# A layer of attention, convolution and feed-forward: LayerNorm by thirds, five cache buffers, gated loads, a last block in four tiles

**Profile.** One profiled execution on the slowest core, in us unless ns is written; L12 is line 12 of the kernel. 1 busy time (PEld: TensorE's weight loads), 2 busy tenths in 40 slices (PEclk: granted clock), 3 DMA queues, 4 the chain that ended last, 5 costly groups with the idle time before them and its releaser, 6 DMA issues.

```text
span 1646.2 us, 28992 instructions; the slowest of 8 cores (1632.8 to 1646.2 us)
## 1 busy us (share of the span) xinstructions
PE 1545.1 (94%) x10962; PEld 1043.7 (63%) x10996; DVE 777.9 (47%) x1080; ACT 484.0 (29%) x1035; POOL 210.3 (13%) x311
## 2 busy tenths in 40 slices
PE   3899999999787899999999999999999999999974
PEld 2566557887555666656666666666666666665554
DVE  0599999898543447561403304204023032041776
ACT  0011222423564633373031140230320311402356
POOL 2000000000011133511000000000000000000432
PEclk9999999999988999999999999999999999999997
DMA  9696673456289963999644444444444444442023
GB/s 141 102 154 117 134 163 94 118 103 135 32 126 154 160 137 87 195 167 168 116 77 78 77 75 73 73 76 77 78 77 78 76 74 70 78 77 39 1 103 105
DMA packets 83625, 167.29 MB, mean 102 GB/s; under 512 B 23792, under 2 KB 51856, under 8 KB 82976
## 3 DMA queue, kind: packets, MB, share of 16 engines
q0 software_dynamic: 47504, 114.54, 44.0%
q1 hardware_dynamic: 35984, 50.89, 12.0%
HBM read 258.67 MB, written 38.06 MB: 180 GB/s over the span
## 4 chain that ended last, share of the span: by engine, by line
PE 86%; DMA 6%; ACT 3%; issue 2%; DVE 1%; POOL 1%; DVEq 0%; ACTq 0%; POOLq 0%; SPq 0%
PE psb L324 81%; DMA sb<-cvP 3%; DMA sb<-winP 3%; DMA sb<-xTP 1%; ACT sb L988 1%; ACT sb L603 1%; PE psb L768 1%; PE psb L737 1%; POOL sb L947 1%; PE psb L775 1%; PE psb L743 1%; PE psb L781 1%; POOL sb L120 0%; PE psb L954 0%; PE psb L697 0%
## 5 line engine op out<-in xcount | busy, mean ns | idle before, releaser
L324 PE MATMUL psb<-sb,sb 128*128 128x344 bf16 (+6 forms) x9682 | 1404.9, 308 | 10.4 <-DMA sb<-winP 4.4
L324 PEld LDWEIGHTS psb<-sb,sb 128*128 128x128 bf16 x9696 | 946.8, 98 | 469.9 <-issue 15.3
L1091 DVE TENSOR_TENSOR sb<-psb,sb 128x344 f32<-128x344 f32 (+3 forms) x288 | 148.4, 516 | 468.0 <-PE psb L324 467.6
L349 DVE SCALAR_TENSOR_TENSOR sb<-sb,sb,sb 128x1062 f32<-128x1062 bf16 x240 | 299.8, 1317 | 1.0
L1068 ACT ACTIVATE sb<-psb 128x344 f32<-128x344 f32 (+3 forms) x192 | 87.4, 455 | 619.3 <-PE psb L324 619.3
L947 POOL TENSOR_TENSOR sb<-sb,sb 128x344 f32<-128x344 f32 (+3 forms) x90 | 89.9, 999 | 161.9 <-ACT sb L945 158.7
L1070 ACT ACTIVATE sb<-sb 128x344 bf16<-128x344 f32 (+3 forms) x192 | 94.1, 490 | 17.7 <-ACT sb L1068 0.2
L120 POOL DMA_DIRECT2D sb<-wdnP x64 | 34.1, 533 | 362.4 <-PE psb L324 362.4
L120 POOL DMA_DIRECT2D sb<-wupP x64 | 34.2, 534 | 361.7 <-PE psb L324 361.7
L975 DVE TENSOR_TENSOR sb<-sb,sb 128x1376 f32<-128x1376 f32 (+3 forms) x48 | 75.8, 1643 | 0.0
L945 ACT ACTIVATE sb<-sb 128x344 f32<-128x344 f32 (+3 forms) x90 | 43.6, 486 | 99.9 <-DVE sb L1025 76.6
(11 more groups left out here) (89 smaller groups left out, 551.7 us busy)
## 6 DMA issues: line engine op xcount, KB each, us to landing
sb<-wupP POOLq DMA_DIRECT2D x64, 512.0 KB, 5.2
sb<-wdnP POOLq DMA_DIRECT2D x64, 512.0 KB, 5.1
sb<-winP POOLq DMA_DIRECT2D x38, 512.0 KB, 10.3
sb<-xTP SPq DMA_DIRECT2D x24, 344.0 KB, 8.1
sb<-woutP POOLq DMA_DIRECT2D x16, 512.0 KB, 14.1
ks<-ck SPq DMA_DIRECT2D x8, 1020.0 KB, 16.5
vs<-cv SPq DMA_DIRECT2D x8, 1020.0 KB, 21.7
sb<-xo POOLq DMA_DIRECT2D x8, 532.0 KB, 25.3
```

Of the source, the lines that this page charges most:

```text
L324: kb.emit("pe", lambda l=l, r=r, i=i: pe.matmul(out_ap, l, r, start=(i == 0), stop=(i == n - 1)), reads=extra_reads, writes=[bank_t[bank_i ...
L349: kb.emit("dve", lambda: dve.scalar_tensor_tensor(out=o, in0=i_, scalar=pch.ap()[:, ch, j:j + 1], in1=o, op0=ALU.mult, op1=ALU.add), reads ...
L1091: kb.emit("dve", lambda: dve.tensor_tensor(out=a, in0=ps, in1=a, op=ALU.add), reads=[bank_t[bi], at_], writes=[at_])
```

**Starting point.**

| | us |
|---|---|
| median of 3 runs | 1648.3 (1647.12 to 1649.02) |
| profiled execution | 1647.19 |
| its span on the slowest core (all: 1632.8 to 1646.2) | 1646.2 |
| PE busy | 1545.1 (94%) |
| DVE busy | 777.9 (47%) |
| ACT busy | 484.0 (29%) |
| POOL busy | 210.3 (13%) |

**Reference program.**

```python
q, k, v, u = split_proj(xp, w_in[l])        # u = a * sigmoid(g)
outs, lses = zip(*[dilated_band_attention(q, k, v, d, w // d) for w, d in DILATED_PATTERNS])
o = combine_patterns(outs, lses)            # 8 heads x 128
...
c = conv_tail(u_ext, ...)                   # silu(layer_norm(depthwise conv width 31)), 1024 channels
...
z = concat([o, c]) @ w_out;  h = layer_norm(alpha * x + z)
y = layer_norm(alpha * h + square(relu(h @ w_up)) @ w_down)      # D_FF = 8192
```

**Change tried.** The statistics of the convolution's LayerNorm come after Q group 9 instead of 12, its squares of channels 6 and 7 two groups sooner, and its Silu from group 14 instead of 15; its operations wait for their own third of the tokens instead of for all. The sample cache has five buffers in place of two, in memory of the inputs, of the convolution and of the projection weights; head 0 is loaded before the last Q head, heads 1 to 3 at the start of attention, the other heads when head 0, 1 and 2 are done. The output weights use other places in another order, and their loads and those of the cache are held back by waits of the issuing engine (`gate`). Copies of the cache in blocks 2 to 5 wait for the hidden units of their block. Statistics of the third tile of LayerNorm 1 come two groups later in feed-forward block 0. The last block has tiles of 392, 344, 184 and 112 tokens instead of 512, 328 and 192; for the last two the sum of x is taken by float32 matmuls with ones, one for each of the 16 channel groups.

```diff
@@ -479,7 +479,7 @@
     kb.emit("act", lambda: act.copy(out=u6c.ap(), in_=u_ext.ap()[:, 6, :]), reads=[u_t[6], ust_t], writes=[u6c_t])
     vscr_v = vscr_d.rearrange("(j p) n -> p j n", p=128)
     vscr_t = [Tk("vscr%d" % i) for i in range(4)]
-    masks = at(SL + 16384, [128, 7, 512], BF16)
+    masks = at(SL + 16448, [128, 7, 512], BF16)
     csq = [at(TMP + i * 9952, [128, 354], F32) for i in range(2)]
     csq_t = [Tk("csq%d" % i, inherit=k_dead, strict=True) for i in range(2)]
     csq_rot = Rot([0, 1])
@@ -491,11 +491,11 @@
         src = cacc.ap()[:, ch, t0:t0 + n]
         if ch == 0:
             kb.emit("act", lambda: act.activation(out=Q1.ap()[:, t0:t0 + n], in_=src, func=AF.Square),
-                    reads=cacc_t[ch], writes=[Q1_t[q]])
+                    reads=[cacc_t[ch][q]], writes=[Q1_t[q]])
         else:
             si = csq_rot.next()
             kb.emit("act", lambda: act.activation(out=csq[si].ap()[:, :n], in_=src, func=AF.Square),
-                    reads=cacc_t[ch], writes=[csq_t[si]])
+                    reads=[cacc_t[ch][q]], writes=[csq_t[si]])
             kb.emit("dve", lambda: dve.tensor_tensor(out=Q1.ap()[:, t0:t0 + n], in0=Q1.ap()[:, t0:t0 + n],
                                                      in1=csq[si].ap()[:, :n], op=ALU.add),
                     reads=[Q1_t[q], csq_t[si]], writes=[Q1_t[q]])
@@ -594,7 +594,7 @@
             ts = [cacc_t[c][q] for c in range(4 * k, 4 * k + 4)]
             kb.emit("dve", lambda: dve.tensor_tensor(
                 out=a, in0=a, in1=B.ap()[:, t0:t0 + n].unsqueeze(1).to_broadcast([128, 4, n]), op=op),
-                reads=sum([cacc_t[c] for c in range(4 * k, 4 * k + 4)], []) + [Bt[q]], writes=ts)
+                reads=ts + [Bt[q]], writes=ts)
 
     def ln_silu_c(q, ch):
         t0, n = CT3[q]
@@ -603,11 +603,29 @@
             kb.emit("act", lambda: act.activation(out=cB.ap()[:, ch, o0:o0 + a1 - a0], in_=cacc.ap()[:, ch, a0:a1],
                                                   func=AF.Silu, bias=pch.ap()[:, ch, 33:34],
                                                   scale=pch.ap()[:, ch, 32:33]),
-                    reads=cacc_t[ch] + [pch_t], writes=[cB_t[q]])
+                    reads=[cacc_t[ch][q], pch_t], writes=[cB_t[q]])
+
+    kv_off = [XO + 16512, XO + 24768, CV + 25152, SL, SL + 8224]
+    kc = [at(o, [128, 2048], BF16) for o in kv_off]
+    vc = [at(o + 4096, [128, 16, 129], BF16) for o in kv_off]
+    kv_t = [None] * 5
+    kv_of = [3, 2, 0, 1, 4, 3, 2, 0]
+
+    def kv_open(i, deps):
+        kv_t[i] = Tk("kv%d" % i, inherit=deps)
+        kb.emit("dve", lambda: dve.memset(vc[i].ap()[:, :, 128:129], 1.0), writes=[kv_t[i]])
+
+    def sample_load(h):
+        i = kv_of[h]
+        kb.dma("pool", [(kc[i].ap(), ckT_d[h * 128:(h + 1) * 128, :]),
+                        (vc[i].ap()[:, :, 0:128], cvP_d[h].rearrange("p (t d) -> p t d", t=16))], writes=[kv_t[i]])
 
     silu_q = []
     for h in range(8):
         sl = wseq_slot[32 + h]
+        if h == 7:
+            kv_open(3, sum([slot_t[i].alldeps() for i in range(3)], []))
+            sample_load(0)
         for ti, (t0, n) in enumerate(T3):
             bi = mm_rot.next()
             group(bi, banks[bi].ap()[:, :n],
@@ -616,10 +634,10 @@
             kb.emit("act", lambda: act.copy(out=QT.ap()[:, h, t0:t0 + n], in_=banks[bi].ap()[:, :n]),
                     reads=[bank_t[bi]], writes=[QT_t[h]])
             k = h * 3 + ti
-            if k in (8, 9, 10):
-                q_accum(6, k - 8)
-                q_accum(7, k - 8)
-            if k == 12:
+            if k in (6, 7, 8):
+                q_accum(6, k - 6)
+                q_accum(7, k - 6)
+            if k == 9:
                 for q in range(3):
                     ln_stats_c(q)
                 for q in range(3):
@@ -628,8 +646,8 @@
                     ln_norm_c(q, ALU.subtract)
                     ln_norm_c(q, ALU.mult)
                 silu_q = [(q, ch) for q in range(3) for ch in range(8)]
-            if k >= 15:
-                for _ in range(3):
+            if k >= 14:
+                for _ in range(2 if k < 16 else 3):
                     if silu_q:
                         ln_silu_c(*silu_q.pop(0))
         w_load(1)
@@ -657,22 +675,12 @@
     R_t = [Tk("R%d" % i, inherit=ln_dead) for i in range(2)]
     oA = at(XO, [128, 8, NT], BF16)
     oA_t = Tk("oA", inherit=xo_dead)
-    kc = [at(XO + 16512 + i * 8224, [128, 2048], BF16) for i in range(2)]
-    vc = [at(XO + 16512 + i * 8224 + 4096, [128, 16, 129], BF16) for i in range(2)]
-    kv_t = [Tk("kv%d" % i, inherit=xo_dead) for i in range(2)]
     ao_s = at(TMP + 10240, [8, 512], BF16)
     ao_s_t = Tk("aos", inherit=ln_dead)
     S_rot = Rot([0, 1, 2, 3])
-    for i in range(2):
-        kb.emit("dve", lambda: dve.memset(vc[i].ap()[:, :, 128:129], 1.0), writes=[kv_t[i]])
-
-    def sample_load(h):
-        kb.dma("pool", [(kc[h % 2].ap(), ckT_d[h * 128:(h + 1) * 128, :]),
-                        (vc[h % 2].ap()[:, :, 0:128], cvP_d[h].rearrange("p (t d) -> p t d", t=16))], writes=[kv_t[h % 2]])
-
     def sample_S(h):
         bi = S_rot.next()
-        k_, t_, e_, et = kc[h % 2], kv_t[h % 2], Es[h % 2], Es_t[h % 2]
+        k_, t_, e_, et = kc[kv_of[h]], kv_t[kv_of[h]], Es[h % 2], Es_t[h % 2]
         for j in range(16):
             kb.emit("pe", lambda j=j: pe.matmul(banks[bi].ap()[:, j * 8:(j + 1) * 8],
                                                 k_.ap()[:, j * 128:(j + 1) * 128],
@@ -691,7 +699,7 @@
                     reads=[et, msam_t], writes=[et])
 
     def sample_O(h):
-        v_, t_, e_, et = vc[h % 2], kv_t[h % 2], Es[h % 2], Es_t[h % 2]
+        v_, t_, e_, et = vc[kv_of[h]], kv_t[kv_of[h]], Es[h % 2], Es_t[h % 2]
         ob = S_rot.next()
         for j in range(16):
             kb.emit("pe", lambda j=j: pe.matmul(banks[ob].ap()[0:8, 0:129], e_.ap()[:, j * 8:(j + 1) * 8],
@@ -794,7 +802,7 @@
                 reads=[bank_t[ob], R_t[ri]], writes=[oA_t])
 
     pc_off = [SL + i * 4096 for i in range(6)] + [CV + 8768 + i * 4096 for i in range(4)] \
-        + [XO + 16512 + i * 4096 for i in range(4)] + [XC + i * 4096 for i in range(2)] \
+        + [XO + 16512 + (i // 2) * 8256 + (i % 2) * 4096 for i in range(4)] + [XC + i * 4096 for i in range(2)] \
         + [CV + 25152 + i * 4096 for i in range(2)]
     pc_ap = [at(o, [128, 2048], BF16) for o in pc_off]
     pc_t = [None] * 18
@@ -803,9 +811,7 @@
         for i in ids:
             pc_t[i] = Tk("pcw%d" % i, inherit=deps)
 
-    wo_slot = [0, 1, 2, 3, 8, 9, 10, 11, 12, 13, 6, 7, 4, 5, 14, 15]
-    for i in range(4):
-        claim([i], slot_t[i].alldeps() + sum([x.alldeps() for x in vst_t], []))
+    wo_slot = [8, 9, 12, 13, 3, 0, 1, 2, 10, 11, 6, 7, 4, 5, 14, 15]
     claim([8, 9], cv_dead)
     wo_next = [0]
 
@@ -816,7 +822,7 @@
             wo_next[0] += 1
 
     xr = [at(CV + 25152 + i * 2752, [128, 2, 344], F32) for i in range(4)]
-    xr_t = [Tk("xr%d" % i, inherit=cv_dead) for i in range(4)]
+    xr_t = [None] * 4
     xr_next = [0]
     LAG2 = 4
     XRL = [(0, p_) for p_ in range(8)]
@@ -834,12 +840,25 @@
             kb.dma("sp", [(xr[k % 4].ap(), xTP_d[t, pr].rearrange("p (a n) -> p a n", a=2))],
                    writes=[xr_t[k % 4]])
 
-    sample_load(0)
+    kv_open(2, cv_dead)
     sample_load(1)
+    kv_open(0, xo_dead)
+    sample_load(2)
+    kv_open(1, xo_dead)
+    sample_load(3)
+    kv_open(4, sum([slot_t[i].alldeps() for i in range(4)] + [x.alldeps() for x in vst_t], []))
     LAG = 3
     items = [dict(h=h, f=f, b=b) for h in range(8) for f in range(2) for b in range(6)]
     items = items[0:5] + items[6:11] + [items[5], items[11]] + items[12:]
-    s_at = {2: 0, 3: 1, 5: 2, 6: 3, 8: 4, 9: 5, 11: 6, 12: 7}
+
+    def gate(eng, tks):
+        for t in tks:
+            for d in t.alldeps():
+                if d[3] != eng:
+                    kb._wait(eng, {d[0]: d})
+
+    s_at = {2: 0, 4: 1, 5: 2, 7: 3, 8: 4, 10: 5, 11: 6, 13: 7}
+    wo_at = {24: 1, 30: 1, 49: 1, 54: 1, 57: 1, 67: 1, 70: 1, 73: 1, 85: 1, 88: 1}
     pend = []
     later = []
     for n_, it in enumerate(items + [None] * LAG):
@@ -859,18 +878,28 @@
         if ph == 5 and un in s_at:
             h = s_at[un]
             sample_O(h)
-            if h + 2 < 8:
-                sample_load(h + 2)
-            if h < 6:
-                wo_load(1)
+            if h < 3:
+                gate("pool", [kv_t[kv_of[h]]])
+                if h == 0:
+                    sample_load(4)
+                sample_load(h + 5)
+            if h == 3:
+                claim([12, 13], kv_t[1].alldeps())
+            if h == 4:
+                claim([3], kv_t[4].alldeps())
+            if h == 5:
+                claim([0, 1, 2], kv_t[3].alldeps() + kv_t[4].alldeps())
+            if h == 7:
+                claim([10, 11], kv_t[0].alldeps())
             if h % 4 == 3:
                 later.append((n_ + 2, lambda h=h: sample_T(h)))
         if n_ == 80:
-            for _ in range(4):
```

(108 more changed lines are left out.)

**After the run.** The edit saved 1.7% of the run time.

The changed kernel takes 1619.3 us (median; undisturbed runs 1618.05 to 1619.43) beside 1647.8 us for the kernel before: a ratio of 0.9829, 95% interval 0.9816 to 0.9842, so 28 us faster.

The account below looks back on a forecast made before the run. TensorE was taken to bound the kernel (1545 of 1646 us busy). From 1648 us, minus 14 (before attention), 16 (in attention), 4 (last block) and 3 (other statistics) gave 1611 us, range 1596 to 1626.

Parts of the forecast that it names:

- Entry to attention: Before attention: earlier statistics and Silu per third hide the Silu under the projections; 12 us of waits and 2 of clock, minus 14.
- The 2 us of clock: Before attention: 2 us regained from the ten microseconds behind the Silu wait, which showed a granted clock of 0.50.
- Attention: In attention: five buffers, first load before attention and output weights moved behind remove most waits for cvP; minus 16 us net.
- 13 us of waits: In attention: of the 14.4 us that PE waits for cvP with two buffers, 13 us go.
- 5 us of clock: In attention: 5 us regained from PE's lowered clock, which was 0.54 in the window 510:520.
- the one given back: In attention: 2 us lost because the first cache loads now meet the v16 gathers.
- Last block: In the last block: waits, clock and tail regained, against sums on PE and smaller matmuls; minus 4 us net.
- 7 us of PE's waits for POOL: In the last block and between projection and feed-forward: 7 of 11.4 us of waits for POOL's sum of squares come back.
- the tail's term: Behind the last groups of the last block: 112 columns instead of 192 take 9 us off the tail.
- The price of the sums on PE: In the last block: sums on PE cost about 2.2 ns a column over 16 x 296 columns, 10 us.
- Statistics two groups later: Moving the other statistics, those outside the last block, two groups later: minus 3 us.
- The strongest way to the other side: Loads three deep starve PE as attention starts; PE's extra 13 us in the last block stay exposed: 1653 us; slower 0.02.

**Why the prediction was right, and where its terms were off.**

The forecast was 1611 us, 37 us faster, with 1596 to 1626 as its range. The kernel took 1619.3 us, 28 us faster: the direction and the two places that pay, the entry to attention and attention itself, were right, and every gain was sized too large.

**The main cause** is that attention no longer waits for the sample cache. Before, with two buffers, a head's K and V (1 MB of bf16) could be asked for only when the head two before it was done; PE waited 12.8 us for them (mean of the cores), and the granted clock fell to 0.54 in the window 510 to 520 on the slowest core, close to the lower of its two levels (0.50, 1.2 GHz). The five buffers with their earlier loads, put alone into the old kernel, take the waits to 0.1 us, attention from 134.3 to 121.1 us and the kernel to 1633.4 us (ratio 0.9925), nearly half of the 28 us. Neither output weights that are held back (1648.8 us by itself) nor the even spacing of the sample heads (1650.0 us in the better of two runs) does anything without the buffers. That the first load now goes out before attention was not run apart, but before the change no core waited for the first three heads; the first wait on every core was for the fourth. The Trainium skill (DMA: Bandwidth & Descriptors, Queues, rings and completion order) says that each DMA engine takes turns between the queue rows that have work. The traces fit that, though they show no turns: with the five buffers alone the loads of the gathered V, on SP's queue, land after a median of 24.7 us instead of 13.5 (core 0 in both), and the cache loads, on POOL's queue, after 31.0 us (slowest core) instead of 17.8. A deeper queue is worth its lead and not its speed.

**Entry to attention: forecast -14, measured -10.1 at the entry.** The forecast was that Silu on ACT would hide under the Q projection. It does: PE waited 12.1 to 12.7 us for it before, 1.4 to 1.6 us after, and the entry is 10.1 us shorter. The 2 us of clock did not come with it: with the LayerNorm part alone PE is busy for 114.4 us of attention, as before. What was missed is what follows. The LayerNorm part alone takes 9.7 us from the entry, and attention gives 3.0 us back: PE now reaches the gathered V (1 MB through SP's queue, which waits for the convolution's buffer) before it has landed, 4.6 us of wait where there was none. That load goes out 10.2 us sooner too, but takes 17.1 us to land instead of 10.8; the likely reason, not shown apart, is that the cache loads now go out beside it. That kernel's mean span is only 6.5 us shorter. LayerNorm alone and buffers alone make 6.5 + 12.9 = 19.4 us of mean span; together, with the old last block, they make 21.8 (1640.2 to 1618.4). Of the 2.4 us between, 0.6 belong to feed-forward; the rest stays open, and the same attention code differs by 1.2 us between profiled executions (121.7 to 122.9).

**Attention: forecast -16, measured -12.6.** The sum took 13 us of waits and 5 us of clock off and gave 2 back, because the first cache loads now meet the gathers of V. In the mean of the cores the waits for the cache were 12.8 us and are gone, and PE's busy time for the same matmuls fell by 4.0 us (114.4 to 110.4) as its granted clock rose from 0.90 to 0.94; so these two terms were nearly right. The term that was too small is the one given back: the new wait for the gathered V is 4.3 us in the mean, 8.8 on the worst core. Together the three make 12.5 of the 12.6. The reason given for it was mostly wrong as well: with the five buffers alone this wait is 1.5 us, and with the earlier LayerNorm and only two buffers it is 4.6. It comes for the most part from the shorter entry. The Trainium skill (TensorE: Matmul & The Clock Gate, Part 1) says that PE drops to half its clock when it stands idle and comes back when it is busy again; the traces agree: before, the window 450 to 460 with its idle stretch showed a granted clock of 0.50, the lower level, and the busy window from 480 on showed 1.00, the upper one (2.4 GHz).

**Last block: forecast -4, measured -2.6.** The step that failed is that 7 us of PE's waits for POOL would come back here or at the turn to feed-forward. PE waited for POOL's sum of squares 11.4 us in the whole kernel before, and that total was taken as if it could be shared out between these two places. It is three waits: 1.3 us before feed-forward, 5.3 us in the last block, and 4.8 us in the tail, where PE has nothing else to do and a shorter wait is already in the tail's term. PE's waits of the kernel before on core 0, from 690 to 730 us, in the last block up to the last matmul (1496 to 1624), and in the tail (columns: us in total, times, longest):

```profile
PE psb L954 <- ACT sb L945: 1.6, 1, 1.6
PE psb L954 <- POOL sb L947: 1.3, 1, 1.3
...
PE psb L954 <- POOL sb L947: 5.3, 1, 5.3
PE psb L324 <- ACT sb L1070: 3.8, 3, 1.6
PE psb L954 <- DVE sb L938: 2.1, 1, 2.1
...
PE psb L954 <- POOL sb L947: 4.8, 1, 4.8
PE psb L954 <- DVE sb L938: 4.0, 1, 4.0
```

The changed kernel has in the last block, up to its last matmul, on core 0:

```profile
PE psb L324 <- ACT sb L1101: 6.6, 4, 2.9
PE psb L1178 <- DVE sb L1122: 2.6, 6, 0.7
```

So 11.2 us of waits became 9.2: one more tile brings one more turn from up to down projection, where PE waits for the last hidden unit, 2.9 us in the smallest. Beside that stand a PE that is busy for longer, 125.3 us instead of 114.8 (+10.5, forecast +13), and a shorter tail, 13.6 us instead of 23.1 (-9.5, forecast -9). With the old three tiles put back the changed kernel takes 1623.2 us (ratio to before 0.9841, beside 0.9829 with the four tiles), and feed-forward and last block together are 2.6 us longer, beyond the spread of the cores (934.3 to 934.7 us against 931.7 to 932.1).

**The price of the sums on PE** was forecast at 10 us. Their own instructions show 14.0 us (changed kernel, core 0, the last block up to the last bf16 matmul: window, length, PE busy, weight loads busy, clock, DMA):

```profile
1463.10:1597.90 134.80, 14.04 (x60) 9.02 (x61) 1.00 0.18 60
```

But these instructions overlap with the matmuls beside them. In the chain that ended last a sum adds 0.34 us on 184 columns and 0.27 on 112, 9.8 us for 16 of each, as forecast. With the sums back on DVE all of PE's busy time in the block falls by 6.7 us (125.3 to 118.6), part of it at a lower granted clock (0.91 instead of 1.00 from 1560 to 1580). And busy time is not what they cost. Without them PE reaches its last bf16 matmul only 2.2 us earlier in the block, because its waits there grow from 9.2 to 13.2 us, 4.9 of them for DVE's evictions and 1.7 for DVE's sums, and the tail grows from 13.6 to 17.6 us, 3.9 of it a wait for DVE's last sum; the kernel takes 1623.1 us. In the tiles of 184 and 112 columns, from 1560 us to the last bf16 matmul, DVE is then fuller than PE (29.3 against 26.4 of 36.4 us). The sums on PE are a gain of 1.6 us for the block (mean of the cores), not the loss that the forecast booked.

**Statistics two groups later: forecast -3, measured about -0.6.** The two kernels with the old last block differ by 0.6 us in feed-forward and last block together (935.1 and 934.5), and PE's waits at this turn were 2.9 us before and are 2.3 us after: the kernel before lost little here. The copies' waits, forecast to change nothing, lie in the same 0.6 us; neither was run alone. The same holds for the waits in front of the output weights: without them the changed kernel takes 1620.7 us, ratio 0.9831 beside 0.9829.

The strongest way to the other side, 1653 us, needed cache loads three deep to delay the gathers, and so to starve PE, by more than the buffers save. With the five buffers alone PE waited 1.5 us for the gathered V, in the changed kernel 4.3 us, against 12.8 us saved.

**To carry to other kernels.**

When PE waits for loads that come one for one with their use, count how long before its need each can be issued: lead has to exceed the landing time, which grows with the number of loads in flight (17.8 to 31.0 us here), and spacing or moving other traffic did not replace buffers. When work before a load is shortened, ask what the load then meets: of 9.7 us gained at the entry alone, attention gave 3.0 back. Split a row of waits by stage before counting it as a gain, since what lies in the tail is not available twice. And price work moved onto a busy engine by the stage's end, not by the time its instructions show: sums that show 14 us on PE cost 2 us there and saved 4 in the tail.

**What was not expected of the hardware.**

A load of one head's V took a median of 17.8 us to land with two buffers and 31.0 us with five, up to 37.4 us for the slowest, with the same bytes to move (slowest core of each; over the cores the medians are 14.2 to 19.4 and 27.9 to 33.1 us); the share of the DMA engines was already about one in both (0.91 to 1.26 in the windows from 480 to 560 us with two buffers, 1.01 to 1.26 from 480 to 550 with five), but with two buffers it fell to 0.21 and 0.18 in the windows at 560 and 580, once the last head's load, issued at 541.6 us, had landed; the four output weights that follow wait for its buffer.

One float32 sum on 184 columns (two instructions) adds 0.34 us between two groups in the chain of the changed kernel that ended last, where overlap with the groups beside it is not counted, and shows as 0.55 us in the timeline behind a wait. First the chain (start, us, what ran), then the timeline:

```profile
1574.88 0.34 PE psb L1178 x2
1575.23 0.63 PE psb L324 x8
```

```profile
1563.03 0.55 PE L1178 MATMUL psb<-sb,sb 128*128 128x184 f32 x2 [0.57 <-DVE sb L1122]
```

At 0.34 us for 184 columns that is 1.8 ns a column. The forecast's 2.2 ns came from 1.43 us on 328 columns, halved as if the two instructions were two sums. They are one: 4.4 ns a column, behind a wait of 5.3 us and at a granted clock of 0.50 (window 1600.7 to 1602.1). At full clock the kernel before took half of that for its sums on 512 columns, two of them in 1.9 us (busy us, mean ns of one instruction, idle before), 1.9 ns a column. So the halved slow price fell near the fast one by luck.

```profile
L954 PE MATMUL psb<-sb,sb 128*128 128x512 f32 x4 | 1.9, 592 | 0.0
```
